# Two weight loads issued earlier and the slot weights computed ahead of the row numbers, in a two-layer attention and mixture-of-experts trunk

## The diff under test

On SyncE, the first expert's down weights and the third expert's up weights are issued when the last step of the output projection is done. Before, the first waited for the stored rows as well, and the second for the first gather. The third expert's down weights still wait for the first gather. On VectorE, the sum of the two choices ("chosen") is formed from its factors ahead of the two one-hots, its zeros are written earlier, the part of slot_weights that leads to the weight table's operand (now "weigh") runs before the row numbers are read from the table's bank, and the copy into wbig runs behind the row numbers. GpSimd waits before the first gather for the row numbers, no longer for the semaphore that follows both reads of that bank.

```diff
@@ -613,14 +613,12 @@
 
 
                 is_full(sp, ("wo", 3, 1), layer)
-                for i in range(2):
-                    sp.wait_ge(s_rows[i], 16 * (NT // 2) * (layer + 1))
                 load_down(layer, 0, 0)
-
-
-                sp.wait_ge(s_gat[0], 16 * (layer * len(range(0, NE, 3)) + 1))
                 for half in range(2):
                     load_rows(layer, 2, 2, half, 1)
+
+
+                sp.wait_ge(s_gat[0], 16 * (layer * len(range(0, NE, 3)) + 1))
                 load_down(layer, 2, 2)
 
                 def load_expert(e, slot):
@@ -697,7 +695,8 @@
                 pool.wait_ge(s_ret, RH * (layer + 1))
                 nc.gpsimd.memset(at(XG0, 3 * 512), 0.0).then_inc(s_xgz, 1)
                 pool.wait_ge(s_xgz, layer + 1)
-                pool.wait_ge(s_tab, layer + 1)
+                b, n = result(("table",), layer)
+                pool.wait_ge(freed[b], 2 * n - 1)
                 for i in range(2):
                     pool.wait_ge(s_rows[i], 16 * (NT // 2) * (layer + 1))
 
@@ -1011,7 +1010,7 @@
                 ts(gath[:, c0:c1], bank[b][:, 0:c1 - c0], k("off"), None, ALU.add).then_inc(freed[b], 1)
                 return ts(slot_tok[:, c0:c1], bank[b][:, 0:c1 - c0], float(EMPTY), None, ALU.add)
 
-            def slot_weights(layer):
+            def weigh(layer):
 
                 dve.wait_ge(s_rexp, 2 * layer + 2)
                 link(red(gsum, gs, AX.X, ALU.add))
@@ -1020,6 +1019,8 @@
                 link(tt(wk[:, 1, :], wk[:, 0, :], ed, ALU.mult))
                 tt(hot_w, a12f.rearrange("p k t e -> p (k t) e"), each(wk.rearrange("p k t -> p (k t)"), NE), ALU.mult
                    ).then_inc(s_wtin, 1)
+
+            def slot_weights(layer):
                 b, n = result(("wtab",), layer)
                 is_full(dve, ("wtab",), layer)
                 nc.vector.tensor_copy(slot_w[:, 0:NE], bank[b][:, 0:NE]).then_inc(freed[b], 2)
@@ -1040,10 +1041,11 @@
                 link(nc.vector.scalar_tensor_tensor(out=ein, in0=o1, scalar=NEG, in1=ein, op0=ALU.mult, op1=ALU.add))
                 link(red(m2, ein, AX.X, ALU.max))
                 first_of(ein, m2, k("o"), o2, ef, EPG)
+                link(tt(ein, o1, o2, ALU.add))
+                tt(chosen[:, 0:NT, :].rearrange("p t (g e) -> p t g e", g=NG), each(og, EPG),
+                   ein.unsqueeze(2).broadcast_to([P, NT, NG, EPG]), ALU.mult).then_inc(s_hot, 1)
                 for a, o_ in ((a1, o1), (a2, o2)):
                     link(tt(a, each(og, EPG), o_.unsqueeze(2).broadcast_to([P, NT, NG, EPG]), ALU.mult))
-                link(nc.vector.memset(chosen[:, NT, :].bitcast(F32), 0.0))
-                tt(chosen[:, 0:NT, :], a12f[:, 0, :, :], a12f[:, 1, :, :], ALU.add).then_inc(s_hot, 1)
                 tt(hot_exp[:, :, :], a12f.rearrange("p k t e -> p (k t) e"), each(k("row"), NE), ALU.mult
                    ).then_inc(s_tabin, 1)
 
@@ -1059,11 +1061,12 @@
                     tt(hot_slot[:, own, :], over(k("slot"), NT), each(p_rank[:, own], P), ALU.is_equal
                        ).then_inc(s_hots, 1)
 
+                weigh(layer)
+                b, n = result(("table",), layer)
+                rows_of(layer, ("table",), 0, NE).then_inc(freed[b], 1)
                 for i in range(2):
                     dve.wait_ge(s_rows[i], 16 * (NT // 2) * (layer + 1))
                 link(nc.vector.tensor_copy(wbig, each(nfe[:, layer, :].rearrange("p (h j) -> p j h", h=2), SLOTS)))
-                b, n = result(("table",), layer)
-                rows_of(layer, ("table",), 0, NE).then_inc(freed[b], 1)
                 is_taken(dve, ("table",), layer)
                 dve.sem_inc(s_tab, 1)
 
@@ -1251,6 +1254,8 @@
                             is_taken(dve, ("wo", t, 0), layer)
                             is_taken(dve, s, layer)
                             dve.sem_inc(s_xmid, 1)
+                            if t == NT - 1:
+                                link(nc.vector.memset(chosen[:, NT, :].bitcast(F32), 0.0))
                     elif kind == "fT":
                         t, half = s[1], s[2]
                         b, n = result(s, layer)
```

## What the kernel has to compute

```python
def hierarchical_moe(h, ...):
    g_logits = hf @ w_router_group + b_router_group
    g_w, g_idx = max and argmax of softmax(g_logits)
    e_in_group = (hf @ w_router_expert + b_router_expert)[group g_idx]
    top_v, top_i = lax.top_k(e_in_group, 2)
    weights = g_w * softmax(top_v)
    ...                                   # tokens sorted by expert, in blocks
    a = silu(xblk @ w_expert_gate[e]) * (xblk @ w_expert_up[e])
    y = a @ w_expert_down[e]              # (., 1024) x (1024, 512), twice, then (., 512) x (512, 1024)
    out = segment_sum(y * weights, tok)

for layer in range(2):
    x = x + mixer(rmsnorm(x), ...)
    x = x + hierarchical_moe(rmsnorm(x), ...)
return rmsnorm(x)
```

## Where the time went without the edit

| what | before |
|---|---|
| time, median of 3 runs | 1585.97 us (1584.45 to 2491.24) |
| profiled execution: its own time | 1589.44 us |
| profiled execution: span | 1587.4 us |
| PE busy | 1484.9 us, 94% |
| DVE busy | 800.5 us, 50% |
| ACT busy | 339.2 us, 21% |
| DMA queue q1 | 450.18 MB, 71.5% of 16 engines |
| HBM read | 464.84 MB |
| chain that ended last | PE 65%, SPq 24%, DMA 4%, DVE 3% |

### Its profile

The page is one execution under the profiler, slowest core; times in us unless marked ns, Lnnn a source line. Parts: engine busy times, 40 slices in busy tenths (PEclk is TensorE's granted clock), DMA queues, the critical chain, the costliest instruction groups (busy, mean ns, idle before and its releaser), DMA issues.

```text
span 1587.4 us, 19196 instructions
## 1 busy us (share of the span) xinstructions
PE 1484.9 (94%) x7242; PEld 788.8 (50%) x7242; DVE 800.5 (50%) x1451; ACT 339.2 (21%) x646; POOL 267.8 (17%) x156
## 2 busy tenths in 40 slices
PE   5999999799999999899899999996999999998986
PEld 4877757643333333333378777585333333333332
DVE  4037764435555555454550587535355555545445
ACT  5335553100000000000152356610000000000002
POOL 3443322010000000000134331411000000000001
PEclk9999999789999999999999999996999999999998
DMA  4532144499999999999733321446999999999994
GB/s 146 154 87 74 41 159 182 189 374 419 419 418 418 419 419 418 420 419 420 297 117 93 80 67 28 159 195 261 405 420 419 419 419 419 418 419 419 419 420 204
DMA packets 124460, 464.04 MB, mean 292 GB/s; under 512 B 18994, under 2 KB 62130, under 8 KB 74960
## 3 DMA queue, kind: packets, MB, share of 16 engines
q1 hardware_dynamic: 117040, 450.18, 71.5%
q0 software_dynamic: 6272, 12.60, 2.1%
q10 hardware_dynamic: 1056, 0.00, 0.0%
HBM read 464.84 MB, written 6.29 MB: 297 GB/s over the span
## 4 chain that ended last, share of the span: by engine, by line
PE 65%; SPq 24%; DMA 4%; DVE 3%; issue 2%; ACT 1%; DVEq 0%; ACTq 0%
SPq L561 20%; PE bank L1609 16%; PE bank L1624 8%; PE bank L1462 5%; PE bank L1464 5%; PE bank L1463 5%; PE bank L1586 5%; SPq L571 4%; DMA area<-in_w_expert_up_dram 3%; PE bank L1528 2%; PE bank L1529 2%; PE bank L1530 2%; PE bank L1447 2%; PE bank L1445 2%; PE bank L1446 2%
## 5 line engine op out<-in xcount | busy, mean ns | idle before, releaser
L1609 PE MATMUL bank<-area 128*64 128x512 f32 x2048 | 469.7, 609 | 26.9 <-DMA area<-in_w_expert_up_dram 24.3
L1300 DVE TENSOR_TENSOR xres<-xres,bank 128x512 f32<-128x512 f32 x512 | 316.3, 679 | 2.1 <-PE bank L1586 2.1
L1609 PEld LDWEIGHTS bank<-area 128*64 128x64 f32 x2048 | 142.3, 139 | 320.6 <-issue 274.3
L1624 PE MATMUL bank<-area 128*64 128x512 f32 x1024 | 233.8, 598 | 6.9 <-DVE area L1307 2.1
L705 POOL DMA_INDIRECT area<-rows,gath x64 | 72.0, 1125 | 761.8 <-PE bank L1578 728.6
L1281 DVE TENSOR_TENSOR area<-area,bank 128x256 f32<-128x256 f32 x64 | 26.9, 421 | 339.8 <-ACT area L932 339.8
L680 POOL TENSOR_TENSOR w_lo<-area,w_hi 128x1024 fp32r<-128x1024 f32 x58 | 142.6, 2461 | 297.0 <-ACT w_hi L772 297.0
L932 ACT ACTIVATE area<-bank 128x256 f32<-128x256 f32 x64 | 24.6, 384 | 549.7 <-PE bank L1609 549.7
L1462 PE MATMUL bank<-h_hi,w_hi 128*128 128x512 f32 x336 | 134.7, 401 | 3.1 <-DVE h_lo L1129 3.1
L1624 PEld LDWEIGHTS bank<-area 128*64 128x64 f32 x1024 | 67.9, 136 | 131.7 <-issue 109.6
L1464 PE MATMUL bank<-h_hi,w_lo 128*128 128x512 f32 x336 | 131.1, 390 | 0.0
(11 more groups left out here) (171 smaller groups left out, 1647.6 us busy)
## 6 DMA issues: line engine op xcount, KB each, us to landing
area<-in_w_expert_up_dram SPq DMA_DIRECT2D x128, 1024.0 KB, 26.7
area<-in_w_expert_gate_dram SPq DMA_DIRECT2D x128, 1024.0 KB, 24.4
area<-in_w_expert_down_dram SPq DMA_DIRECT2D x64, 2048.0 KB, 28.7
area<-in_w_in_dram SPq DMA_DIRECT2D x58, 512.0 KB, 3.8
area<-in_w_out_dram SPq DMA_DIRECT2D x4, 2048.0 KB, 10.2
rows<-area POOLq DMA_DIRECT2D x8, 512.0 KB, 3.2
xres<-in_x_dram SPq DMA_DIRECT2D x4, 512.0 KB, 6.4
area<-in_decay_dram SPq DMA_DIRECT2D x2, 1024.0 KB, 5.8
```

The lines of the kernel that those rows point to most:

```text
L1300: tt(xs, xs, bank[4 + i][:, :], ALU.add).then_inc(s_sa[i], 1)
L1609: last = mm(bank[1][SLOTS * half:SLOTS * (half + 1), :], xT[:, c % 4, c // 4, :], w[:, :, c, 256 * half:256 * (half + 1)], start=(c == 0), ...
L1624: last = mm(bank[3][SLOTS * half:SLOTS * (half + 1), :], hx[:, c % 2, c // 2, :], w[:, c, 512 * half:512 * (half + 1)], start=(c == 0), st ...
```

## On the chip

Run time stayed within half a per cent, down by 0.27%.

The changed kernel takes 1582.03 us (median of 19 runs, 1580.04 to 1584.14); the kernel before, beside it, 1585.23 us (median of 19). The ratio is 0.9973, interval 0.9964 to 0.9982: 4.3 us faster (0.0027 x 1585.23; the interval leaves 2.9 to 5.7 us), and certainly not by 2%. The two medians by themselves differ by 3.2 us. One run of before, 2491.24 us, was disturbed and is left out of the ratio, as is one of 5160.58 us beside the experiments. Outside the stretch that was changed, single executions differ by microseconds: from the 32nd expert of the first layer to the second layer's last addition of the output projection, the profiled ones took 292.91 us before and 291.23 after.

The account below looks back on a forecast made before the run. The prediction took the expert weight stream as the bound, its fifth-expert loads released by TensorE in the second expert's gate and up product; 2.5 us a layer, 5 in both, 1585.97 - 5 = 1581 us, range 1575.5 to 1585.5.

Parts of the forecast that it names:

- What sets the end: From the fifth expert on, the weight stream bounds; a layer ends earlier only by as much as that expert's load issue does.
- The early loads: 4 MB of loads moved to about 301 fill idle transfer time, but the stream then runs dry: 0.0 us by itself.
- The shorter way to the first product: TensorE's routing: weight table straight behind number table 2.0 us, choices summed earlier about 0.5 us; 2.5 us a layer.
- The weight table: On TensorE, it follows the number table at once, with five VectorE operations no longer ahead of it: 2.0 us.
- the gather's start: First gather, begun at 316.94 before, would begin near 315.6 and land near 318.5, as the weight table ends.
- the gather itself: First gather from start to landing, 316.94 to 319.88 before: 2.9 us, assumed to stay.
- The rival: Row store shares DMA engines with early weights, lands after 315, delays gathers two or three us a layer: about 1587 us.
- The clock: A shorter pause might spare half-clock matmuls of the first two experts on TensorE; gain then up to 10 us.

## Review

### Why the prediction was right in the time and wrong in two of its terms

Forecast were 1581.0 us, 5 us less, and a range of 1575.5 to 1585.5; measured were 1582.03 us, 4.3 us less. That the sum came so near is in part luck: one of its terms was too large and another was missing.

**What sets the end.** The prediction said that a layer ends earlier only by as much as the fifth expert's first load is issued earlier. For the kernels that issue the two loads early this holds closely: with their issue at 43.4 to 47.9 us behind the last addition of the output projection, the 31st expert ends 422.8 to 423.4 us later in the first layer of all five, and 424.0 to 424.2 in the second layer of four (425.0 in the fifth). It is only half of the rule, though. The other bound is the weight queue. With the new order alone the issue came 2.2 and 2.6 us earlier than before, and the end only 1.9 and 1.8, since the queue was full with no gap (DMA share 1.01 to 1.02). Where small matmuls in TensorE's waits brought the issue of that kernel's first layer another 1.73 us forward, the end followed by only 0.62. In the kernel before, both bounds lay close together: the share was still 0.98 in the 2 us ahead of the issue and fell to 0.80 in the next 2.

**The early loads, counted by themselves "as 0.0 us".** This step failed. Issued early, the 4 MB do leave the queue dry, as was said (share 0.54 in the 4 us around the issue), but before the change the queue still held a backlog at that moment (0.98 just ahead of it), and the gain fits the removal of that backlog: from issue to end the changed kernel takes 1.4 and 1.0 us less (422.90 and 424.18 against 424.27 and 425.13). With the early loads alone the kernel took 1583.3 us, 0.9986 of before (0.9974 to 0.9998), though its one trace shows 0.9 us less from issue to end in the first layer and only 0.1 in the second; with them taken back out of the changed kernel it kept 1.9 us of the 4.3.

**The shorter way to the first product, "2.5 us a layer".** This term was mis-sized. The weight table did come forward as forecast (16.19 to 13.70 us behind the last addition of the output projection: 2.49, of which the number table's start gave 0.34 and the wait behind it 2.15), but the first product only by 1.19 and 1.37 us, since the gather took over as what it waits for (1.11 us in the trace). The step that failed is the gather's start "near 315.6", that is 14.25 us behind that addition, where it came at 15.42 and 14.80: 0.6 us were allowed from the number table's end to the gather. The row numbers stand 0.3 us behind that end, but GpSimd starts 1.2 us behind it in the second layer (1088.14 + 1.86 = 1090.00, gather at 1091.18). Before it was 1.4 us (315.50 to 316.94), so cutting a semaphore and a write from that path saved about 0.3 us. In the second layer the gather itself also took 3.3 us to its landing (1094.52 - 1091.18), where 2.9 were forecast.

**The rival: a row store slowed by the early weights.** Its mechanism is real. The store of the last rows landed 3.2 us behind its issue before and 10.5 us after in the first layer; in both layers of the four kernels that issue these loads at once it took 8.7 to 10.5. In the changed kernel's first layer it held the gather at 15.42 us behind the last addition, where the other layer has 14.80. Of that difference the store has about 0.4 us: from VectorE's last write of the row numbers the gather started 1.40 us later there and 0.97 in the other layer. That is not the two or three that the rival needed. The Trainium skill, "DMA: Bandwidth & Descriptors", section "Queues, rings and completion order", says that each DMA engine goes round-robin between its queue rows and drains a whole packet before it switches; the slowed store agrees with that, while no trace here shows the order of the packets. Holding the loads for the store is no way out: it cost everything (1587.39 us), because the same loads then ran into the gathers.

**The clock.** The prediction left up to 10 us to a clock that a shorter pause would keep up. In the profiled executions it did not happen: the first two experts' products took 18.6 and 18.4 us together in the changed kernel (18.3 and 18.7 before), with a granted clock of 0.50 up to the first product and again in the second. Over all executions a small part may still be the clock's: those with a mean granted clock of 0.972 took 1582.3 us on average in the changed kernel (7) and 1585.2 in the kernel before beside the experiments (12), 2.9 us apart, and the changed kernel had none below 0.971, the kernel before 25 of 57. A shorter wait at half clock raises this mean by itself, so the split is not shown. The Trainium skill, "Trainium Architecture — The Big Picture", section "What this means for kernel authors", says that TensorE runs at 1.2 or 2.4 GHz depending on recent activity. The trace agrees in that 0.50 is granted where TensorE mostly waits (304 to 312: 1.29 of 8 us busy), but it also grants 0.51 at 340 to 344, in a product that it works on without a pause.

**Main cause of the measured 4.3 us.** Each layer's end came 2.4 and 2.6 us earlier. Of that, 1.0 and 1.7 us are the earlier issue of the fifth expert's loads, by the shorter way to the first product, and 1.4 and 1.0 us are the shorter time from that issue to the end, which fits the backlog that the early loads took out of the queue. Two errors of about a microsecond a layer cancelled, by luck: one term was too large, the other was missing. The two profiled traces thus show 5.0 us in both layers, which lies within the interval of the times (2.9 to 5.7). The split between the two halves of the change rests on one trace each; the times give each half about half (1.9 us with the new order alone, interval 0 to 3.6, and 2.2 us with the early loads alone, interval 0.3 to 4.1).

### What to carry to other kernels

Where a stream of weights and the engine that frees its buffers are both nearly full, look for the point where they meet, and ask of each part of a change which of the two it moves: one alone gains until it meets the other, both together gain more (here 1.9 and 2.2 us alone, 4.3 together). A prefetch into idle queue time is not free of cost merely because that time was idle: small transfers beside it, here the row store and the gather, took 1.6 to 3.3 times as long, so place it where none of them is about to be waited for. When the work ahead of a wait is shortened, the next input of that wait takes over; cost its whole path, with the time from one engine's write to the next engine's start, from the trace.

### What was not expected of the hardware

- A gather with 4 MB of weight loads issued 7.7 and 7.2 us ahead of it took 6.4 and 5.3 us to its landing, against 2.9 and 3.3 with an idle queue.
- A 512 KB store from GpSimd's queue landed in 3.2 us, and in 8.7 to 10.5 us beside weight loads of SyncE's queue.
- The granted clock of TensorE fell to 0.50 about a microsecond ahead of the second expert's gate and up product and was 0.50 in its first part (341 to 345 in the kernel before, 0.51 in 340 to 344 of the changed one). The kernel before had TensorE busy for 10.85 of 12 us at 0.93 (324 to 336) and for all of the next 4 at 0.91, with the fall at their end.
- Thirty matmuls of constants a layer, in waits, made two kernels 3.3 and 4.0 us faster, and spread the times of the changed one more widely (1571.18 to 1586.42 against 1580.04 to 1584.14), with mean granted clocks of 0.974 to 0.986 against 0.971 to 0.974.
